# Expert spreading in pieces, and a projection whose last two tiles go half by half, on one Trainium2 core

## The chip, the cores and the metric

The kernel runs on one core of a Trainium2 chip, as one launch. The metric is the device time in microseconds (us). The kernel before takes 1773.11 us, the median of three runs.

## The reference

A sequence of 512 tokens of width 1024 (and a context of 256) goes through two transformer layers. The first has a token mixer with differential attention and gated recurrences, then a feed-forward of 16 experts in which each expert chooses 64 tokens. The second is a gated delta net and an MLP of width 4096. All is float32. What the change touches is the end of the first layer:

```python
y_lat, y_ctx = token_mixer(...)                      # ends in the product with w_out
x_lat = x_lat + gt1 * rmsnorm(y_lat, norm_post_mix[l])
h_lat = modulate(rmsnorm(x_lat, norm_pre_ffn[l]), sh2, sc2)
f_lat = expert_choice_ffn(h_lat, w_router[l], w_gate[l], w_up[l], w_down[l])
x_lat = x_lat + gt2 * rmsnorm(f_lat, norm_post_ffn[l])
```

In `expert_choice_ffn` the router's softmax gives each token an affinity to each expert; each expert takes the 64 tokens of highest affinity, computes `(silu(h @ w_gate) * (h @ w_up)) @ w_down` on them, scaled by the affinity, and the results are added back to their tokens.

## The kernel before

The program is written by hand for each engine: TensorE (PE) for matmuls, ScalarE (ACT), VectorE (DVE), GpSimd (POOL), and SyncE (SP), whose queue issues the transfers. Semaphores order the engines; within an engine the order of the program holds, and a wait stops all that is behind it on that engine. A stage is a block of such programs, and all engines meet at its end.

**Weights and their slots.** Weights come in slabs of 2 MB (2048 KB). `stream` (L227) issues one transfer per slab, in order, and `freed` names the semaphore that says that the slab before in the same slot is used. The experts' slabs are numbered 0 to 95 here (`S_EXP` + n): two each for gate, up and down, in the order of `EXPERT_SLABS`, so 12 for a pair of experts. They go through eight slots in the order of `EXPERT_SLOTS`, and slab 8 has a place of its own that is used once. Slots 0 to 3 are the ring that other stages share, 4 to 7 lie in memory that other stages use for something else: slot 4 over `mixT`, slot 6 over the router's weights and `mixT_lo`, slot 7 over the tiles of `x`. In the stage before, ring slots 2 and 3 hold the leading parts of the two halves of w_out, slots 0 and 1 the low parts. Slab n + 8 can be loaded when slab n is used (from slab 9 on).

**`mix_and_project` (L1202).** Gated outputs of attention and recurrence, 512 tokens in four tiles t of 128, are turned (`turn_mix`), split into a leading and a low part (ACT `mix_leading`, DVE `mix_rest`), and multiplied with w_out, in two halves of 512 columns. One product is `product_hi` and `product_lo` (24 matmuls), and its result lies in bank 2t + half. When it is complete, `n.ready` counts up. `norm_steps` then has, for each tile: ACT squares of both halves (`act_first`), DVE's gate and add to x (`dve_gate`, `dve_add`), ACT's second squares (`act_second`), DVE's `dve_second`, PE's `n.turn`, the copies of ACT and DVE that apply the modulation (`take`), and PE's `logits` and `folded` for the router. ACT's order for tile t is

```python
mix_leading(t + 1); take(t - 1); n.act_first(act, t); take_parts(t - 1); n.act_second(act, t)
```

and DVE's is `mix_rest(t + 1)`, `take(t - 1)`, `dve_gate(t)`, `dve_add(t)`, `dve_second(t)`. PE's order is the one written out in the diff below. SP saves each tile of x to DRAM (`x_spill`).

**`route` (L1549).** Softmax of the logits, eight rounds of top-8 search on DVE, and the place of each token in each expert's list. SP waits until x is saved, and loads further slabs.

**`experts` (L1696).** For a pair of experts, `gather` collects the chosen tokens by matmuls with a one-hot matrix into `xin`. For each expert e: `up_product` for gate and up (two slabs each, eight matmuls of 512 columns per slab in the program), `turn_hidden(e - 1)`, `down_product(e - 1)`. The outputs of a pair, split in a leading and a low part `m.y`, are spread back to all tokens by `spread_pair`: eight pieces q (four tiles, two halves), two matmuls each, into banks 0 and 1 in turn; DVE (`add_pair`, L1925) adds each to `expert_sum`. The last pair is spread by the tail (`output_norms`), which also needs x, read back from DRAM (L1765, `x_back`), before its first add (L1135, L1138).

## Time and profile before

| | |
|---|---|
| median of three runs | 1773.11 us (1770.38 to 1774.16) |
| profiled execution, span from first to last instruction | 1772.7 us |
| PE busy | 1646.5 us, 93% |
| PE weight loads | 1186.8 us, 67% |
| DVE busy | 755.4 us, 43% |
| ACT busy | 547.1 us, 31% |
| DMA | 323.32 MB, mean 182 GB/s |
| mean granted clock of PE | 0.974 |

The profile is of one execution. PE is the matmul engine, PEld its weight loads, SPq the queue of SP, which issues the transfers; L1794 is line 1794 of the kernel. A granted clock of 1.0 is 2.4 GHz, 0.5 is 1.2 GHz. The profile gives no other time of the profiled execution than its span. The projection lies from about 455 to 535 us, the router's search up to 554 us, the experts up to about 1011 us, the norm and turns behind them up to about 1048 us.

### The profile page before, as it was taken

Reading aid. Unit: us, or ns where it says so; the run is one execution under the profiler, and the core shown is the slowest. Engines: PE = TensorE matmul, PEld = TensorE weight load, DVE = VectorE, ACT = ScalarE, POOL = GpSimd, SP = SyncE. Lnnn points to the kernel's source line nnn. Section 1 sums busy time; section 2 is a strip of 40 time slices with the busy share of each in tenths; the row PEclk is TensorE's granted clock in tenths of the full one; section 3 lists DMA queues with packets and bytes.
Section 4 is the critical chain, followed back from the end, with each engine's and each line's share of the span. In section 5 each row is a group of like instructions: output and inputs, shape, how many; then the busy total and the mean of one; then the engine's idle time right before and its main releaser. Section 6 shows DMA issues by size and latency. Waiting matters only on the chain. (4 is left out here: it accounts for less than half of the span.)

```text
span 1772.7 us, 25242 instructions
## 1 busy us (share of the span) xinstructions
PE 1646.5 (93%) x10830; PEld 1186.8 (67%) x10830; DVE 755.4 (43%) x1145; ACT 547.1 (31%) x982; POOL 113.8 (6%) x96
## 2 busy tenths in 40 slices
PE   4999998989885999999999979999989999999998
PEld 1777887767763443444434368887777888888886
DVE  3424223879744122122221386754537633333333
ACT  3311222752441111111011243324466332313142
POOL 0011000000000000000000002211230020101010
PEclk9999999998996999999999989999999999999999
DMA  9211211127229999999999942210002162222201
GB/s 362 91 48 48 95 48 49 47 89 295 94 112 369 417 430 426 431 429 431 430 430 429 415 153 95 95 48 1 4 4 84 45 228 95 95 96 94 95 1 48
DMA packets 64839, 323.32 MB, mean 182 GB/s; under 512 B 6396, under 2 KB 10828, under 8 KB 50008
## 3 DMA queue, kind: packets, MB, share of 16 engines
q1 hardware_dynamic: 64728, 321.71, 45.5%
q8 instruction: 86, 1.41, 0.3%
q14 instruction: 25, 0.20, 0.0%
HBM read 315.41 MB, written 6.29 MB: 181 GB/s over the span
## 5 line engine op out<-in xcount | busy, mean ns | idle before, releaser
L1794 PE MATMUL bank<-ring,xinT 128*64 128x512 f32 x544 | 120.0, 594 | 1.7 <-ACT slot_affinity L1872 1.7
L618 DVE TENSOR_TENSOR in_w_lo<-ring,in_w_hi 128x1024 fp32r<-128x1024 f32 x32 | 42.8, 1336 | 172.5 <-ACT in_w_hi L580 172.5
L3116 DVE TENSOR_TENSOR mlp_w_lo<-ring,mlp_w_hi 128x1024 fp32r<-128x1024 f32 x60 | 74.1, 1235 | 84.3 <-ACT mlp_w_hi L3061 84.3
L1794 PE MATMUL bank<-expert_slab,xinT 128*64 128x512 f32 x480 | 106.0, 594 | 0.0
L257 PE MATMUL bank<-h4T_hi,mlp_w_hi 128*128 128x512 f32 (+1 forms) x288 | 105.5, 366 | 0.3 <-PEq L2811 0.3
L257 PE MATMUL bank<-h4T_lo,mlp_w_hi 128*128 128x512 f32 (+1 forms) x288 | 105.3, 366 | 0.0
L257 PE MATMUL bank<-h4T_hi,mlp_w_lo 128*128 128x512 f32 (+1 forms) x288 | 105.3, 365 | 0.0
L3061 ACT ACTIVATE mlp_w_hi<-ring 128x1024 fp32r<-128x1024 f32 x60 | 63.4, 1056 | 117.6 <-PE bank L257 117.6
L257 PE MATMUL bank<-mlp_w_hi,up_hi 128*128 128x512 f32 x256 | 99.6, 389 | 0.0
L257 PE MATMUL bank<-mlp_w_lo,up_hi 128*128 128x512 f32 x256 | 99.6, 389 | 0.0
L257 PE MATMUL bank<-mlp_w_hi,up_lo 128*128 128x512 f32 x256 | 99.6, 389 | 0.0
L257 PE MATMUL bank<-hT_hi,in_w_hi 128*128 128x512 f32 (+1 forms) x256 | 95.0, 371 | 1.8 <-ACT v L610 1.8
L580 ACT ACTIVATE in_w_hi<-ring 128x1024 fp32r<-128x1024 f32 x32 | 33.9, 1058 | 190.0 <-PE bank L257 177.4
L257 PE MATMUL bank<-hT_hi,in_w_lo 128*128 128x512 f32 (+1 forms) x256 | 90.7, 354 | 0.0
L257 PE MATMUL bank<-hT_lo,in_w_hi 128*128 128x512 f32 (+1 forms) x256 | 90.3, 353 | 0.0
L1794 PEld LDWEIGHTS bank<-ring,xinT 128*64 128x64 f32 x544 | 39.0, 137 | 75.3 <-issue 75.3
L1794 PEld LDWEIGHTS bank<-expert_slab,xinT 128*64 128x64 f32 x480 | 34.5, 137 | 64.6 <-issue 64.6
L3136 DVE TENSOR_TENSOR up_lo<-mlp_relu,up_hi 128x512 fp32r<-128x512 f32 x32 | 22.1, 692 | 119.3 <-ACT up_hi L3075 119.3
L1814 PE MATMUL bank<-expert_slab,expert_hiddenT 128*64 128x512 f32 x304 | 67.2, 594 | 0.0
L1954 DVE TENSOR_TENSOR expert_out_lo<-bank,expert_out_hi 64x512 fp32r<-64x512 f32 x32 | 22.0, 688 | 100.8 <-ACT expert_out_hi L1895 100.3
L1895 ACT ACTIVATE expert_out_hi<-bank 64x512 fp32r<-64x512 f32 x32 | 18.9, 591 | 147.9 <-PE bank L1814 147.5
L1777 PEld LDWEIGHTS bank<-onehot,xn 128*128 128x128 f32 x512 | 59.5, 197 | 7.1 <-issue 5.7
(467 smaller groups left out, 3466.5 us busy)
## 6 DMA issues: line engine op xcount, KB each, us to landing
expert_slab<-w_down SPq DMA_DIRECT2D x19, 2048.0 KB, 20.6
ring<-w_gate SPq DMA_DIRECT2D x18, 2048.0 KB, 16.7
ring<-w_up SPq DMA_DIRECT2D x16, 2048.0 KB, 19.1
expert_slab<-w_up SPq DMA_DIRECT2D x16, 2048.0 KB, 18.5
ring<-mlp_w SPq DMA_DIRECT2D x15, 2048.0 KB, 8.3
expert_slab<-w_gate SPq DMA_DIRECT2D x14, 2048.0 KB, 15.5
ring<-w_down SPq DMA_DIRECT2D x13, 2048.0 KB, 19.3
ring<-w_ada SPq DMA_DIRECT2D x12, 2048.0 KB, 10.3
```

The costliest lines, as they stand in the source:

```text
L257: mm = pe.matmul(out, x, y, start=(start and i == 0), stop=(stop and i == 2))
L580: act.activation(shaped(bufs[q % NB][0], by_rows), slab_part(m, s, i, by_rows), ACT.Copy).then_inc(w_hi, 1)
L618: dve.tensor_tensor(lo, slab_part(m, s, i, by_rows), hi, ALU.subtract).then_inc(w_lo, 1)
L1777: mm = pe.matmul(bank[:, k // 4, (k % 4) * P:(k % 4 + 1) * P], m.xn2[:, t, k * P:(k + 1) * P], m.onehot[:, t, :], start=(t == 0), stop=(t ...
L1794: mm = pe.matmul(bank[half * H:(half + 1) * H, b, :], xin[:, 4 * r + k, (e % 2) * H:(e % 2 + 1) * H], expert_slab(m, s)[:, k, half * COLS: ...
L1814: mm = pe.matmul(bank[half * H:(half + 1) * H, 7, :], hidT[:, k, r * H:(r + 1) * H], expert_slab(m, s)[:, k, half * COLS:(half + 1) * COLS ...
L1895: act.activation(m.y[0][r * H:(r + 1) * H, half * COLS:(half + 1) * COLS], bank[half * H:(half + 1) * H, 7, :], ACT.Copy).then_inc(y_hi, 1)
L1954: dve.tensor_tensor(m.y[1][dst], bank[half * H:(half + 1) * H, 7, :], m.y[0][dst], ALU.subtract).then_inc(y_lo, 1)
L3061: act.activation(shaped(bufs[q % NB][0], n is not None), slab_part(m, s, i, n is not None), ACT.Copy).then_inc(w_hi, 1)
L3116: dve.tensor_tensor(lo, slab_part(m, s, i, n is not None), hi, ALU.subtract).then_inc(w_lo, 1)
L3136: dve.tensor_tensor(up[1][:, u % KD, :], sq[:, u % 2, :], up[0][:, u % KD, :], ALU.subtract).then_inc(up_lo, 1)
```

## The change

The change has three parts. (1) In `experts`, `spread_pair` becomes `spread_piece`, one piece at a time, which `up_product` issues between its steps: for odd e from 3 on, pieces 0 to 5 after steps 2 to 7 of the gate product and pieces 6 and 7 after the first two steps of the up product. (2) The order of the slots changes, slabs 0 and 1 are issued in `mix_and_project` after product (3, 0), slabs 2, 3 and 4 after the last product, and the spills of tiles 2 and 3 after them. (3) PE's order in `mix_and_project` puts the first halves of tiles 2 and 3 behind each other, then their second halves; `PRODUCTS` is the order in which products are complete, and ACT waits by it.

```diff
-EXPERT_SLOTS = (3, 0, 1, 7, 4, 5, 6, 2)
+EXPERT_SLOTS = (2, 0, 3, 1, 4, 5, 6, 7)
...
+    def ready_by(t, i):
+        return (order.index((t, i)) if order else 2 * t + i) + 1
...
     def act_first(act, t):
         for i in range(2):
-            act.wait_ge(n.ready, 2 * t + i + 1)
+            act.wait_ge(n.ready, ready_by(t, i))
...
+PRODUCTS = ((0, 0), (0, 1), (1, 0), (1, 1), (2, 0), (3, 0), (2, 1), (3, 1))
...
             stream(sp, m, I, S_EXP + 5, S_EXP + 6)
-            for t in range(TT - 1):
+            def spill(t):
                 sp.wait_ge(n.added, t + 1)
                 sp.dma_start(m.x_spill[:, t, :], m.x[:, t, :]).then_inc(m.x_kept, 16)
+
+            spill(0)
+            sp.wait_ge(n.ready, PRODUCTS.index((3, 0)) + 1)
+            stream(sp, m, I, S_EXP, S_EXP + 2)
+            spill(1)
             sp.wait_ge(n.ready, 2 * TT)
-            stream(sp, m, I, S_EXP, S_EXP + 1)
-            stream(sp, m, I, S_EXP + 1, S_EXP + 3, lambda s: (n.ready, 2 * TT))
-            sp.wait_ge(n.added, TT)
-            sp.dma_start(m.x_spill[:, TT - 1, :], m.x[:, TT - 1, :]).then_inc(m.x_kept, 16)
+            stream(sp, m, I, S_EXP + 2, S_EXP + 5)
+            for t in range(2, TT):
+                spill(t)
...
             pe.wait_ge(gated_out, TT)
-            for t in range(1, TT):
-                product_hi(t, 0)
-                product_lo(t, 0)
-                if t + 1 < TT:
-                    if t + 1 == TT - 1:
-                        pe.wait_ge(mod_ready, 2)
-                    turn_mix(t + 1)
-                if t >= 2:
-                    folded(t - 2)
-                n.turn(pe, t - 1)
-                product_hi(t, 1)
-                product_lo(t, 1)
-                logits(t - 1)
-            folded(TT - 2)
-            n.turn(pe, TT - 1)
-            logits(TT - 1)
-            folded(TT - 1)
+            product_hi(1, 0)
+            product_lo(1, 0)
+            turn_mix(2)
+            n.turn(pe, 0)
+            product_hi(1, 1)
+            product_lo(1, 1)
+            logits(0)
+            pe.wait_ge(mod_ready, 2)
+            turn_mix(3)
+            pe.wait_ge(mix_lo, 6)
+            product_hi(2, 0)
+            product_lo(2, 0)
+            folded(0)
+            pe.wait_ge(mix_lo, 8)
+            product_hi(3, 0)
+            product_lo(3, 0)
+            n.turn(pe, 1)
+            product_hi(2, 1)
+            product_lo(2, 1)
+            logits(1)
+            product_hi(3, 1)
+            product_lo(3, 1)
+            folded(1)
+            n.turn(pe, 2)
+            logits(2)
+            folded(2)
+            n.turn(pe, 3)
+            logits(3)
+            folded(3)
...
             sp.wait_ge(m.x_kept, 16 * TT)
-            stream(sp, m, I, S_EXP + 3, S_EXP + 5)
             stream(sp, m, I, S_EXP + 6, S_EXP + 9)
...
-            def up_product(e, name, b, part_ready, ready):
+            def up_product(e, name, b, part_ready, ready, between=()):
+                pieces = iter(between)
...
-                    mm.then_inc(ready if r else part_ready, 1)
+                        if k == 3:
+                            mm.then_inc(ready if r else part_ready, 1)
+                        piece = next(pieces, None)
+                        if piece is not None:
+                            spread_piece(*piece)
...
+            def spread_piece(i, q):
+                t, n = divmod(q, 2)
+                if q == 0:
+                    pe.wait_ge(spread_ready, i + 1)
+                    pe.wait_ge(y_lo, 4 * (i + 1))
+                if q >= 2:
+                    pe.wait_ge(summed, NS * i + q - 1)
+                for part in range(2):
+                    mm = pe.matmul(bank[:, q % 2, :], m.spread[:, i % 2, t * P:(t + 1) * P],
+                                   m.y[part][:, n * COLS:(n + 1) * COLS], start=(part == 0), stop=(part == 1))
+                mm.then_inc(spread_out, 1)
...
-                    up_product(e, "g", 2 + 2 * (e % 2), g_half, g_ready)
-                    if e % 2 and e >= 3:
-                        spread_pair((e - 3) // 2)
+                    spread = [((e - 3) // 2, q) for q in range(NS)] if e % 2 and e >= 3 else []
+                    up_product(e, "g", 2 + 2 * (e % 2), g_half, g_ready, [None, None] + spread[:6])
...
-                    up_product(e, "u", 3 + 2 * (e % 2), u_half, u_ready)
+                    up_product(e, "u", 3 + 2 * (e % 2), u_half, u_ready, spread[6:])
```

## Rows read from the trace of the kernel before

**Rows 1.** The page's slices, 40 of 44.3 us, digits are tenths.

```profile
DMA  9211211127229999999999942210002162222201
```

**Rows 2.** Windows: length, busy us of each engine, then PEclk, DMA share, GB/s.

```profile
365.00:380.00 15.00, 11.06 (x119) 9.38 (x117) 6.54 (x12) 8.22 (x19) 1.29 (x2) 1.00 0.01 2
...
525.00:530.00 5.00, 1.43 (x7) 1.46 (x8) 1.39 (x3) 2.96 (x5) 0.00 (x0) 0.78 0.96 408
530.00:535.00 5.00, 2.19 (x21) 1.26 (x19) 1.81 (x6) 2.08 (x6) 0.00 (x0) 0.50 1.02 436
...
570.00:575.00 5.00, 5.00 (x26) 1.94 (x23) 0.41 (x1) 0.60 (x1) 0.00 (x0) 1.00 0.77 261
...
760.00:800.00 40.00, 40.00 (x224) 18.99 (x222) 6.55 (x11) 4.91 (x14) 0.00 (x0) 1.00 1.01 431
```

**Rows 3.** Timeline of SP's queue: start, us, line, transfer, count.

```profile
522.60 1.09 SPq L227 DMA_DIRECT2D ring<-w_gate  x2
...
542.43 0.33 SPq L227 DMA_DIRECT2D expert_slab<-w_up  x1
...
570.52 0.33 SPq L227 DMA_DIRECT2D ring<-w_down  x1
...
721.56 3.76 SPq L227 DMA_DIRECT2D ring<-w_gate  x2
...
778.60 3.76 SPq L227 DMA_DIRECT2D expert_slab<-w_gate  x2
...
999.24 5.38 SPq L1765 DMA_DIRECT2D x<-x_spill  x1
```

**Rows 4.** Us to landing, for issues at 610.88, 664.51, 949.74, 974.5, 999.24.

```profile
ring<-w_gate SPq DMA_DIRECT2D x1, 2048.0 KB, 8.0
...
expert_slab<-w_gate SPq DMA_DIRECT2D x1, 2048.0 KB, 9.1
...
ring<-w_gate SPq DMA_DIRECT2D x1, 2048.0 KB, 19.0
...
expert_slab<-w_down SPq DMA_DIRECT2D x1, 2048.0 KB, 28.3
...
x<-x_spill SPq DMA_DIRECT2D x1, 2048.0 KB, 19.2
```

**Rows 5.** PE's waits 600 to 1020 (us, times, longest), and DVE's timeline.

```profile
PE bank L1827 <- DVE expert_sum L1925: 4.1, 18, 0.3
...
1018.48 0.16 DVE L1135 RECIPROCAL out_stats<-out_stats 128x1 f32<-128x1 f32 x1 [2.71 <-DMA x<-x_spill]
```

**Rows 6.** PE's timeline: first slabs, around one pair's spreading, last down product.

```profile
566.83 10.52 PE L1794 MATMUL bank<-ring,xinT 128*64 128x512 f32 x48 [1.67 <-ACT slot_affinity L1872]
...
689.07 7.04 PE L1794 MATMUL bank<-expert_slab,xinT 128*64 128x512 f32 x32
696.03 0.50 PE L1827 MATMUL bank<-expert_out_hi,spread 128*128 128x512 f32 x1
...
701.75 0.49 PE L1802 MATMUL bank<-table,expert_hidden 128*128 128x128 f32 x3
...
1003.70 7.09 PE L1814 MATMUL bank<-expert_slab,expert_hiddenT 128*64 128x512 f32 x32
```

**Rows 7.** Timeline of the projection's last tiles: PE, ACT and DVE.

```profile
502.53 1.08 ACT L1382 ACTIVATE mixT<-bank 128x512 fp32r<-128x512 f32 x2 [0.87 <-PE bank L1281]
...
503.16 1.29 DVE L1452 TENSOR_TENSOR mixT_lo<-bank,mixT 128x512 fp32r<-128x512 f32 x2 [1.96 <-ACT mixT L1382]
...
515.92 1.07 PE L1157 MATMUL bank<-table,xn 128*128 128x128 f32 x8
...
517.97 0.61 ACT L1108 ACTIVATE xn<-bank 128x512 f32<-128x512 f32 x1
...
522.60 0.60 ACT L1108 ACTIVATE xn<-bank 128x512 f32<-128x512 f32 x1 [3.93 <-PE bank L1306]
...
528.57 1.94 PE L1157 MATMUL bank<-table,xn 128*128 128x128 f32 x8 [4.15 <-ACT xn L1120]
```

More of the change, by code:

```diff
@@ L1079, in _, with norm_steps @@
                                near[i * B:(i + 1) * B], ACT.Copy)
-def norm_steps(m, tag, x, xn, st, gate=None, gated=None, weight=None, quarters=False):
+def norm_steps(m, tag, x, xn, st, gate=None, gated=None, weight=None, quarters=False, order=None):
     bank = m.bank
@@ L1234, in mix_and_project @@
     st = m.arena("out1_stats", [P, 8, TT], 102)
-    n = norm_steps(m, "out1", m.x, m.xn2, st, m.gate1, lambda t: gated[:, t % 2, :], quarters=True)
+    n = norm_steps(m, "out1", m.x, m.xn2, st, m.gate1, lambda t: gated[:, t % 2, :], quarters=True, order=PRODUCTS)
     h_act, h_dve = m.sem("h2_by_act"), m.sem("h2_by_dve")
@@ L1817, in down_product @@
                     mm.then_inc(y_ready if r else y_half, 1)
-            def spread_pair(i):
-                pe.wait_ge(spread_ready, i + 1)
-                pe.wait_ge(y_lo, 4 * (i + 1))
-                for q in range(NS):
-                    t, n = divmod(q, 2)
-                    if q >= 2:
-                        pe.wait_ge(summed, NS * i + q - 1)
-                    for part in range(2):
-                        mm = pe.matmul(bank[:, q % 2, :], m.spread[:, i % 2, t * P:(t + 1) * P],
-                                       m.y[part][:, n * COLS:(n + 1) * COLS], start=(part == 0), stop=(part == 1))
-                    mm.then_inc(spread_out, 1)
+            def spread_piece(i, q):
[9 more added lines that the diff above has]
+                mm.then_inc(spread_out, 1)
             gather(0)
```

## The prediction

> **What bounds the kernel now.** I read the page's slices first, then windows over the two stages that the change touches, then SP's queue with the landing times, then the waits. In the slices of the experts (554 to 1011 us) the DMA engines stand at nine tenths or more [rows 1], and a window there says it finer: PE busy all of 40 us, and DMA share 1.01 at 431 GB/s [rows 2]. Two things are full side by side, so the question is which one is ahead.
>
> PE sets the pace in the middle. From 600 us on its matmuls wait only for DVE's adds, 4.1 us in 18 times, never for a slab [rows 5]; and SP's issues, each released by PE's use of the slab eight places earlier, repeat every 57.05 us, for a pair of experts (721.56, 778.60) [rows 3]. The DMA engines are slower than that: slab 28, issued at 664.51, lands 9.1 later at 673.6, slab 88, issued at 949.74, lands 19.0 later at 968.7 [rows 4]. That is 295.1 us for 60 slabs, 4.92 us each, 59.0 us for the twelve of a pair. From issue to landing it takes 8.0 us at slab 17 and 28.3 us at slab 95 [rows 4]: a queue that grows. PE never meets it because it starts far behind. It uses slab 28 at 689.07 [rows 6], 15.5 us after its landing, and slab 88 five pairs later, at 974.3, 5.6 us after.
>
> At the end of the stage the norm's first add needs x, read back from DRAM. It is issued at 999.24 and lands at 1018.4, and DVE has then waited 2.71 us for it [rows 3 to 5]. The second norm, the turns and the next projection hang on that add in DVE's order. So the stage ends when one queue of transfers ends: slabs 17 to 95, two slabs of the next weight, x. Its start is PE's: slab 17 lands 8.0 us after its issue at 610.88, not 9 to 28 like those queued behind others. Between the landings of slabs 17 (618.9) and 28 (673.6) lie 54.7 us for 11 slabs, against 54.1 at 4.92: one hole of 0.6 us [rows 4]. Behind it there is none.
>
> **Part 1, the spreading in pieces.** Before, 16 matmuls stand in one block from 696.03 to 701.75, 5.72 us, held up by DVE's adds. PE's slab matmuls of the same 512 columns take 7.04 us for 32, 0.22 each [rows 6], so unhindered the 16 take 3.5. In pieces they stand between steps of 7.04 / 8 = 0.88 us, which gives DVE 1.3 us for an add that takes it under 0.72 (eight in 5.72), so the adds hold up nothing. A change between the two kinds of matmul 16 times a pair is not in this trace: it costs nothing at best, and at worst brings each matmul to 0.29 (1.1 us a pair in all). The saving is 1.1 to 2.2 us; I take 2.0, the end nearest the slab rows, seven times: 14 us of PE (8 to 15).
>
> What does the path get of it? A pair on PE becomes 55.05 us against DMA's 59.0. The 15.5 us of cushion go at 4 us a pair, and from slab 70 to 75 on, near 890 us, PE waits for slabs and runs at DMA's pace. Of 14 us the end keeps only the closed hole before slab 28, because PE frees slab 20 after its first spread: **-0.6 us**. Without any saving on PE the hole stays: 0.
>
> **Part 2, expert slabs put there first.** Before, slabs 0 to 2 go out from 522.60, and 3, 4, 6, 7, 8 from 542.43, behind the spills [rows 3]. After, 0 and 1 go out behind product (3, 0), 2 to 4 behind the last product, 6 to 8 in the router's stage. The spill of tile 2 moves behind slabs 2 to 4 in SP's queue, so with tile 3's it lands a spill's time later (512 KB, a quarter of 4.92 = 1.2 us), and slabs 6 to 8 go out near 543.6 and land by some 562. PE wants slab 0 only at 566.83 [rows 6], behind router, search and gather, which read no slab. And slab 9 has no place to go before slab 0 is used (issue at 570.52) [rows 3]. The two slabs that come earlier buy an idle queue from 562 us on, where now only a dip of the DMA share to 0.77 shows [rows 2]. Worth: **0**; if slabs were late for PE's first use it would be a loss, but 5 us are free. By the new slots x needs slab 88 used, not 92, and the second next weight 91, not 89; both go into a queue that is 19 us deep or more [rows 4], so neither counts.
>
> **Part 3, the order of PE's products.** Product (3, 0) now comes right behind (2, 0) and waits for tile 3's low part. ACT converts it 0.87 us earlier than now, since it no longer waits for PE's turn (502.53 less 0.87), so DVE's part, which ends at 503.16 + 1.29, ends at 503.6 [rows 7]. A product takes 5.76 us (from the end of turn(2), 516.74, to 522.5), a turn 0.82, logits 0.6. So 503.7 + 5.76 + 0.82 (turn 1) + 5.76 + 0.6 + 5.76 = 522.4: the last product ends as now. It is what stands behind it that gets late. Turn(2) and the copies of tile 2 lay under product (3, 1). Product (2, 1) now ends at 516.0, and from first square to turn a tile needs 5.97 us (522.60, 528.57) [rows 7], so turn(2) comes behind the last product and folded(1), at 522.6. In ACT's order the copies of tile 2 stand ahead of both squares of tile 3: now the first square starts 2.05 us after turn(2) starts (515.92, 517.97) and the second can follow 0.65 later. So the second starts at 522.6 + 2.05 + 0.65 = 525.3 instead of 522.60, and DVE's gate of the first half, which slips too, adds 0.1: **+2.8 us**. Nothing covers it: PE idles 4.15 us before turn(3) [rows 7], and router, search, gather and first slab follow from there. All of it reaches the queue's start. Bounds: +1.2 if PE's clock holds through turn(3) and the router (1.94 us at 0.5 against 1.07 at 1.0, 1.6 with the router's matmuls in proportion) [rows 2, 7]; +4.9 if the last product slips by the 1.3 us of DVE's subtractions and DVE's copies of tile 2, behind the turn's second half, hold its gate 0.8 more.
>
> **Sum.** +2.8 - 0.6 + 0 = +2.2 us. The profiled execution spans 1772.7 us, and nothing is shown around the span; the median, 1773.11, is 0.4 above it. That gives 1774.9 for the span and **1775.3 us** for the median.
>
> **A rule against the change.** While PE waits for slabs it works 3.5 of 4.92 us, 71 per cent. From 365 to 380 us it was busy 11.06 of 15, 74 per cent, at a granted clock of 1.00, the 2.4 GHz level; it went to 0.50, 1.2 GHz, in the idle 4.15 us and after (0.78 in 525 to 530, 0.50 in 530 to 535) [rows 2, 7]. I take no loss. The Trainium skill, "TensorE: Matmul & The Clock Gate", section "HAM oscillation — how this bites in real kernels", describes a kernel whose short bursts each wait for a slice's DMA and then run cold every time; by it the sum would be that of the rival on the clock. There the waits are longer than the work, here shorter, and the row at 74 per cent sides with no loss.
>
> **Rivals.**
> - *PE is the bound* (faster). If transfers went faster when asked earlier, -14 + 2.8 = -11 us, 1762. For it: PE has no idle time, and the wait for x is only 2.71 us. Against: the slab's 4.92 us is the same while the queue grows from 9 to 28 us [rows 4], at 431 GB/s [rows 2]. The skill's "DMA: Bandwidth & Descriptors", section "Where 436 GB/s comes from", puts the ceiling of the ports at 435 GB/s, and the trace agrees. 0.09.
> - *The early slabs count*, two of 4.92: -9.8 + 2.2 = -7.6, 1765.5. It needs slab 9 before slab 0 is used, against its slot. 0.04.
> - *The clock holds in tile 3's chain*: +1.2 - 0.6, 1773.7. 0.15.
> - *The clock falls while PE waits for slabs* (slower). A slab at 1.2 GHz takes 7.0 us. With the last n slabs cold PE ends 1.4 + 2.1 n us later than warm. Warm it ends 3.5 behind slab 95's landing (974.5 + 28.3 + 2.2), at 1008.5; DVE wants x 5.0 behind PE's end (1010.8, 1015.8 now) [rows 5, 6] and gets it at 1020.6, so 7.1 are free. It decides from three slabs on; with six, 14.0 - 7.1 + 2.2 = +9.1, 1782. 0.06.
> - *The reordered projection costs more*: +4.9 - 0.6, 1777.4, to 1779 with the runs' spread. 0.09.
> - *As forecast*, 1772.5 to 1778: 0.57.
>
> **Numbers.** About 0.2% (3.5 us) is what a measurement of this kernel can tell from no change. Faster by more: the first two, 0.13, and 0.02 for the runs' spread: 0.15. Slower by more: 0.06, 0.07 of the fifth, 0.09 of the forecast's upper edge: 0.22. Same: 0.63. The range leaves out the first two and the clock's fall, 0.19: 1770 (the lowest run now) to 1779.
>
> **What will show it.** The second square of tile 3 at 525.3 and the first slab matmul near 569.6 (part 3). Slabs 0 and 1 issued near 509.5 and the DMA engines idle from about 562 to 575 (part 2). Slab 28 landing near 675.8; no block of spread matmuls; PE waiting for slabs from about 890 us, at clock 1.0; x landing near 1020.6 with DVE's wait grown (part 1). I am wrong if x lands before 1018, if the first slab matmul is no later than now, or if the clock row drops between 890 and 1010.

## The result, and the profile after

After the change: 1778.95 us, median of 5 runs (1777.92 to 1781.33). Before, with the runs taken beside it: 1773.45 us, median of 5 (1770.38 to 1774.16). The ratio is 1.0034 with a 95% interval of 1.0021 to 1.0046. So the kernel became slower by 4 to 8 us. The time lies inside the predicted range, but above the bound of 0.2% within which "same" was forecast, and 3.7 us above the predicted 1775.3.

The profiled execution of after spans 1776.8 us against 1772.7. The two executions already differ upstream of the change, so I measure every later event from the start of the projection's first transfer (453.04 us before, 451.29 after). Differences of such distances are what "later" means below.

| event | distance before | after | later by |
|---|---|---|---|
| second square of tile 3 starts | 69.56 | 71.87 | 2.3 |
| first slab matmul starts | 113.79 | 117.13 | 3.3 |
| slab 9 issued (slab 0 used) | 117.48 | 122.26 | 4.8 |
| slab 28 landed | 220.6 | 226.3 | 5.7 |
| x landed | 565.40 | 571.19 | 5.8 |
| next stage's first transfer | 595.19 | 601.89 | 6.7 |

With the 1.75 us that the anchor itself is earlier and 0.85 us given back in the rest of the program, 6.7 is the 4.1 us between the spans. The whole loss arises in three places: between the projection and slab 9 (4.8), between slab 9 and x (1.0, of it 0.9 before slab 28 lands), and in the norm behind the experts (0.9). From the landing of slab 28 to that of x it takes the same: 344.8 us before, 344.9 after. The 1.0 between slab 9 and x is the least certain of the three. In eight kernels (before and, of the experiments, e1, e3, e4, e7, e8, e9 and e10) slab 28 goes out the same 93.98 or 93.99 us behind slab 9, and still x lands anywhere between 446.8 (e3) and 448.7 us (e8) behind it; before has 447.9, after 448.9. Of the 1.0, only the 0.55 us by which slab 28 goes out later is tied to the change.

The page's slices of after: in 40 slices, the clock granted to TensorE and the busy share of the DMA engines, in tenths.

```profile
PEclk9999999999996999999999989999999999999999
DMA  9211211027356999999999942210002162222201
```

They look like those of before [rows 1]; a loss of 0.3% is not seen at that grain. SP's queue shows parts 1 and 2 of the change: start, us, line, transfer, count.

```profile
507.78 0.81 SPq L227 DMA_DIRECT2D ring<-w_gate  x2
...
573.55 0.33 SPq L227 DMA_DIRECT2D ring<-w_down  x1
...
725.68 0.33 SPq L227 DMA_DIRECT2D expert_slab<-w_gate  x1
...
783.28 0.33 SPq L227 DMA_DIRECT2D ring<-w_gate  x1
```

Slabs 0 and 1 go out at 507.78 (predicted near 509.5, from an anchor 1.75 later: 0.03 off). Slab 9 goes out at 573.55, because it waits for slab 0's use. The last two rows are the same issue one pair of experts apart: 57.60 us. Before it was 57.05 [rows 3], predicted was 55.05.

The landing times of after, for the issues at 668.08 (slab 28) and 1003.18 (x).

```profile
ring<-w_gate SPq DMA_DIRECT2D x1, 2048.0 KB, 9.5
...
x<-x_spill SPq DMA_DIRECT2D x1, 2048.0 KB, 19.3
```

They answer to the 9.1 and 19.2 of [rows 4]: the queue in front of slab 28 and of x is as deep as it was.

PE's and DVE's timelines of after, around the end of the experts.

```profile
1010.59 7.09 PE L1841 MATMUL bank<-expert_slab,expert_hiddenT 128*64 128x512 f32 x32
```

```profile
1022.58 0.15 DVE L1138 RECIPROCAL out_stats<-out_stats 128x1 f32<-128x1 f32 x1
```

PE ends its last down product at 1017.68, 6.9 us later than before [rows 6] and 8.6 by the distances: the 4.8 of slab 9 and 3.8 more. x lands at 1022.48, 4.0 later and 5.8 by the distances. So the 2.71 us that DVE had waited for x [rows 5] are gone: DVE's own work behind PE's last product ends at 1022.58, when x is just there, and its row names no wait. PE's chain has caught up with the queue. The prediction had it the other way round, with that wait grown.

### The profile page after: what moved, and what is told of

Its sections match the earlier page's. It is cut to its first block and busy times, and to the rows that moved or that the text cites. A ratio compares the mean times of both kernels' runs of the same rounds, so it can differ in the third digit from the quotient of the medians.

```text
span 1776.8 us, 25242 instructions
## 1 busy us (share of the span) xinstructions
PE 1651.7 (93%) x10830; PEld 1179.7 (66%) x10830; DVE 758.3 (43%) x1145; ACT 547.0 (31%) x982; POOL 113.7 (6%) x96
## 5 line engine op out<-in xcount | busy, mean ns | idle before, releaser
L1817 PE MATMUL bank<-ring,xinT 128*64 128x512 f32 x544 | 127.8, 605 | 1.7 <-ACT slot_affinity L1898 1.7
L1817 PE MATMUL bank<-expert_slab,xinT 128*64 128x512 f32 x480 | 111.4, 598 | 0.0
## 6 DMA issues: line engine op xcount, KB each, us to landing
ring<-w_ada SPq DMA_DIRECT2D x12, 2048.0 KB, 10.1
```

The costliest lines, as they stand in the source:

```text
L1817: mm = pe.matmul(bank[half * H:(half + 1) * H, b, :], xin[:, 4 * r + k, (e % 2) * H:(e % 2 + 1) * H], expert_slab(m, s)[:, k, half * COLS: ...
```

## The experiments

All times and ratios are against the kernel before on the same chip; 0.1% is 1.77 us. The brackets are 95% intervals. "Order" is part 3, "slabs" part 2, "pieces" part 1.

### The change without the pieces: e1_block_again

The kernel after, with spread_pair and its call taken back from before:

```
-  up_product(e, "g", 2 + 2 * (e % 2), g_half, g_ready, [None, None] + spread[:6])
+  up_product(e, "g", 2 + 2 * (e % 2), g_half, g_ready)
+  if e % 2 and e >= 3:
+      spread_pair((e - 3) // 2)
```

> The changed kernel with part 1 undone: the spreading is one block again, the products' order and the early slabs stay. Theory A (what the profile after suggests): a piece between slab steps costs 0.82 us where one in the block costs 0.72, so the block gives 0.1 x 8 x 7 = 4 to 6 us of PE back; PE's pair returns from 57.60 to 57.05 us, x decides the end again, and what stays is the later start of the slab queue, 2.3 us from the order alone, up to 4.8 if PE's clock is also lower at the first slab: 1775.8 to 1778. Theory B (the one of the prediction, the queue alone decides): the spreading does not matter, and this kernel takes as long as the changed one, 1779. Theory C (the pieces are all of it): as before, 1773.5.

Measured: 1777.32 us (9 runs), ratio 1.0026 [1.0014, 1.0037]. Most of the loss is there without the pieces.

### The pieces alone: e2_pieces_only

The kernel before, with spread_piece and its calls from after; slots and order untouched.

```
-  up_product(e, "g", 2 + 2 * (e % 2), g_half, g_ready)
-  if e % 2 and e >= 3:
-      spread_pair((e - 3) // 2)
+  spread = [((e - 3) // 2, q) for q in range(NS)] if e % 2 and e >= 3 else []
+  up_product(e, "g", 2 + 2 * (e % 2), g_half, g_ready, [None, None] + spread[:6])
...
+  up_product(e, "u", 3 + 2 * (e % 2), u_half, u_ready, spread[6:])
```

> The kernel before with part 1 alone. Theory A: PE's pair 57.60 us, the last down product ends 3.9 us later (1014.7), 2.7 of which DVE's wait for x swallows, so +1.1 us and up to +1.7 if the hole before slab 28 grows with it: 1774.6 to 1775.2. Theory B: within 0.6 us of before, with a PE pair near 55. Theory C, the pieces are all of the loss: 1779.

Measured: 1777.40 us (11 runs), ratio 1.0021 [1.0012, 1.0030]: the pieces alone cost 3.7 us (2.1 to 5.3), where I had predicted a gain of 0.6 and expected, after seeing the result, a loss of some 1.5. Here are rows of PE, PEld and DVE of the kernel after in one stretch of pieces.

```profile
696.99 0.50 PE L1854 MATMUL bank<-expert_out_hi,spread 128*128 128x512 f32 x1
...
697.33 0.40 PE L1854 MATMUL bank<-expert_out_lo,spread 128*128 128x512 f32 x1
...
697.65 1.08 PE L1817 MATMUL bank<-expert_slab,xinT 128*64 128x512 f32 x4
697.76 0.69 DVE L1951 TENSOR_TENSOR expert_sum<-expert_sum,bank 128x512 f32<-128x512 f32 x1 [0.98 <-PE bank L1854]
698.66 0.19 PEld L1854 LDWEIGHTS bank<-expert_out_hi,spread 128*128 128x128 f32 x1 [0.81 <-DVE expert_sum L1951]
698.66 0.50 PE L1854 MATMUL bank<-expert_out_hi,spread 128*128 128x512 f32 x1
```

From piece to piece it is 1.67 us (696.99 to 698.66). The four slab matmuls between them take 7.04 / 32 x 4 = 0.88 by [rows 6], or 0.86 by the spacing inside a product. That leaves 0.81 us for a piece of two matmuls, 0.41 each, and 6.5 us for eight, against 5.72 in the block. (The pairs differ by only 0.55 us, 57.60 against 57.05: the block is entered and left once too, which its 5.72 us do not count.) The fourth and fifth row also teach a caution: the LDWEIGHTS names DVE's sum as what it waited for, but a piece only needs the sum of two pieces ago, and the one before this piece (697.76) is the next one's condition, not this one's. The releaser that such a row names is inferred, and here it points to an engine that was on time.

In this kernel's profile x lands 1.5 us later than before and the next stage starts 2.8 later. PE ends its last down product 3.9 us later behind slab 9 than before, and DVE's wait for x is gone here too. So a slower PE was paid for once its 2.7 us of slack were used up.

### The order alone: e3_order_only

e1 with the slots and SP's issues of before: only the order of the products and PE's written-out sequence stay.

```
-EXPERT_SLOTS = (2, 0, 3, 1, 4, 5, 6, 7)
+EXPERT_SLOTS = (3, 0, 1, 7, 4, 5, 6, 2)
```

> The kernel before with part 3 alone (products' order; spreading in a block, slots and slab issues as before). Theory A: the second square of tile 3 comes 2.3 us later against the stage's start, the stream of slabs 9 and on starts as much later: +2.3 us, +4.8 if the clock is low at the first slab as in the changed kernel: 1775.8 to 1778. Rival: the order's loss is covered and this kernel stays at 1773.5; then the early slabs or the pieces made it.

Measured: 1777.08 us (12 runs), ratio 1.0020 [1.0009, 1.0030]. The second square of tile 3 is 71.89 behind the anchor, 2.3 later than before, as in after. PE's rows of the gather and of the first slab product in this kernel:

```profile
552.01 10.20 PE L1796 MATMUL bank<-onehot,xn 128*128 128x128 f32 x64 [1.31 <-DVE onehot L1923]
...
565.10 10.28 PE L1813 MATMUL bank<-ring,xinT 128*64 128x512 f32 x40 [1.67 <-ACT slot_affinity L1891]
```

The gather takes 10.20 us where before's takes 9.16 (554.78), and slab 9 goes out at 570.27, 5.17 us behind the first slab matmul, where before's goes out 3.69 behind (566.83 in [rows 6], 570.52 in [rows 3]). The next experiments show what that is.

### The early slabs alone: e4_slabs_only

```
-EXPERT_SLOTS = (3, 0, 1, 7, 4, 5, 6, 2)
+EXPERT_SLOTS = (2, 0, 3, 1, 4, 5, 6, 7)
...
+            sp.wait_ge(n.ready, 2 * TT - 1)
+            stream(sp, m, I, S_EXP, S_EXP + 2)
             sp.wait_ge(n.ready, 2 * TT)
+            stream(sp, m, I, S_EXP + 2, S_EXP + 5)
```

> The kernel before with part 2 alone, as far as the old order allows: the new slots, slabs 0 and 1 behind product (3, 0), 2 to 4 behind the last product, spills of tiles 2 and 3 behind them. Theory A and the prediction: 0 (1773.5), since slab 9 waits for PE's first use whatever lies before; DMA engines idle from about 562 to 573 us. Rival: with the queue running ahead the stage gains up to two slabs, 9.8 us; or the x_kept wait comes later and costs 1.2 us.

Measured: 1772.55 us (11 runs), ratio 0.9998 [0.9987, 1.0009]. A window of this kernel: length, busy us of PE, PEld, DVE, ACT, POOL with their counts, granted clock, DMA share, GB/s.

```profile
564.00:570.00 6.00, 4.46 (x22) 1.94 (x24) 0.65 (x2) 2.49 (x7) 0.00 (x0) 1.00 0.05 20
```

From 564 us on the DMA engines are all but idle (a share of 0.05) until slab 9, issued at 569.22, and the time is that of before. This is what was predicted for part 2.

### Two pieces at a time: e5_two_at_a_time

e2 with the eight pieces in four groups of two:

```
-  up_product(..., [None, None] + spread[:6])
+  up_product(..., [(), (), (), spread[0:2], (), spread[2:4], (), spread[4:6]])
-  up_product(..., spread[6:])
+  up_product(..., [(), spread[6:]])
```

> The kernel before with part 1 in another form: pieces two at a time, in four gaps instead of eight. Theory A (each change from slab matmuls to spread matmuls and back costs about 0.4 us, whatever stands between): four changes less, 8 x 0.43 + 4 x 0.4 = 5.0 us a pair against 6.5 in eight gaps and 5.7 in the block, so PE's pair comes to about 56.2 us, and the time to before's, 1773, x deciding. Rival D (it is the wait for DVE's adds that makes a piece dear, as the waits' row names DVE): two pieces behind each other wait more, not less, and the pair is 57.6 us or over, 1776 to 1777.

Measured: 1772.08 us (10 runs), ratio 0.9997 [0.9988, 1.0007]. PE's rows of this kernel:

```profile
689.65 0.50 PE L1831 MATMUL bank<-expert_out_hi,spread 128*128 128x512 f32 x1
689.99 0.40 PE L1831 MATMUL bank<-expert_out_lo,spread 128*128 128x512 f32 x1
690.23 0.39 PE L1831 MATMUL bank<-expert_out_hi,spread 128*128 128x512 f32 x1
690.45 0.40 PE L1831 MATMUL bank<-expert_out_lo,spread 128*128 128x512 f32 x1
690.78 1.94 PE L1795 MATMUL bank<-expert_slab,xinT 128*64 128x512 f32 x8
692.65 0.50 PE L1831 MATMUL bank<-expert_out_hi,spread 128*128 128x512 f32 x1
```

A group comes every 3.00 us, with eight slab matmuls of 0.214 between: 1.29 us for two pieces, not 2 x 0.81. Two prices explain both kernels: a piece streams in 1.29 - 0.81 = 0.48 us (0.24 per matmul), and each trip from the slab matmuls to the spreading and back costs 0.34 us, however many pieces it holds. In this kernel DVE has two sums to make per group, in the same room, and nothing gets slower. So it isn't DVE. It isn't the semaphores either: a group's second piece has its wait too from the second group on, and its first matmul starts 0.23 us behind the one ahead. The pair of experts takes 56.20 us, x lands 1.6 us sooner behind slab 9 than before, and PE ends its last down product at 1002.7, which is 5.3 us sooner than before by the distances. The time does not change.

### The pieces in another number format: e6_pieces_f32

e2 with both operands of spread_piece read as f32 instead of fp32r:

```
-  m.spread[:, i % 2, t * P:(t + 1) * P], m.y[part][:, n * COLS:(n + 1) * COLS]
+  m.spread[:, i % 2, t * P:(t + 1) * P].bitcast(F32), m.y[part][:, n * COLS:(n + 1) * COLS].bitcast(F32)
```

> Part 1 alone, with the pieces' operands read as float32 instead of float32r, as the slab products' are. A piece has twice the passes then (0.86 us of streaming instead of 0.43). Theory E (the 0.4 us is the change of number format): step and piece repeat every 0.86 + 0.86 = 1.7 to 1.8 us, with no gap left. Theory F (it is the 128-column weight load that the change of stationary operand leaves bare): the 0.4 us stays, 2.1 us. One look: the time is not the point.

Measured: 1845.23 us, one run.

```profile
703.08 1.13 PE L1832 MATMUL bank<-expert_out_hi,spread 128*128 128x512 f32 x2
704.04 1.02 PE L1832 MATMUL bank<-expert_out_lo,spread 128*128 128x512 f32 x2
704.99 1.08 PE L1795 MATMUL bank<-expert_slab,xinT 128*64 128x512 f32 x4
706.00 1.13 PE L1832 MATMUL bank<-expert_out_hi,spread 128*128 128x512 f32 x2
```

My expectation took the f32 matmul for half as dear as it is: one takes two records and some 0.87 us (13.04 us for the 15 unread ones of e10, below, at full clock), so its numbers do not decide anything. The spacing of the starts does. In e5 a group of four fp32r matmuls starts its second 0.34 us behind the first, and the slabs 0.33 behind the fourth, where the ones inside are 0.24 and 0.22 apart: 0.10 and 0.09 more. The eight slab matmuls then need 1.87 instead of 1.71: 0.16 more. Here the first f32 matmul takes 0.96 and the second 0.95, 0.09 and 0.08 more than 0.87, and the four slab matmuls 1.01 instead of 0.86: 0.15 more. The trip costs 0.32 us with the formats alike, 0.34 with them different, and it is spread over the same three places. So the change of format is not what costs.

The trace of before narrows it further, because it has changes of several sorts, and between neighbours of different size the weight load's row (LDWEIGHTS) starts late. Rows of PE and PEld of before:

```profile
695.08 1.03 PE L1794 MATMUL bank<-expert_slab,xinT 128*64 128x512 f32 x4
...
695.08 0.14 PEld L1794 LDWEIGHTS bank<-expert_slab,xinT 128*64 128x64 f32 x2 [0.28 <-issue]
696.03 0.19 PEld L1827 LDWEIGHTS bank<-expert_out_hi,spread 128*128 128x128 f32 x1 [0.81 <-issue]
...
701.52 0.59 PEld L1802 LDWEIGHTS bank<-table,expert_hidden 128*128 128x128 f32 x4
702.28 0.20 PEld L1794 LDWEIGHTS bank<-expert_slab,xinT 128*64 128x64 f32 x4 [0.17 <-issue]
```

The loads at 695.08 belong to the slab matmuls that start 0.43 us later: they lie under the matmuls ahead. The load for the first spread matmul does not; it starts at 696.03 with its own matmul, which comes 0.52 us behind the start of the last slab matmuls instead of 0.43. From 600 to 990 us this holds for all 20 changes from slab matmuls (64 stationary columns) to matmuls with 128: spreading, turns or gather. Back, from the turns to a slab product (as at 702.28), the load is late 14 times of 14, and the first slab matmul comes 0.09 us later than the turns' spacing has it. Where the size stays, nothing is lost: from a down product to a slab product or back 0.42 us, 21 times, and from the last spread matmul to the turns (701.52 for 701.75 in [rows 6]) 0.23 us, 7 times, though number format and kind of work change there. A late load also follows a wait: in the block, a piece that DVE's sums held up has 0.34 us between its two matmuls as well. Among the changes without a wait, then, the price goes with the change between 64 and 128 stationary columns. The 64-column matmuls also stand in twos, one on each half of the bank's partitions, and whether the columns or that pairing makes the price wasn't isolated.

### Squares of tile 3 first: e7_squares_first

e1, with ACT's squares and DVE's gate and add of tile 3 ahead of the copies of tile 2, and folded(2) behind turn(3) on PE:

```
+                if t == TT - 1:
+                    n.act_first(act, t)
                 if t:
                     take(t - 1)
-                n.act_first(act, t)
+                if t < TT - 1:
+                    n.act_first(act, t)
...
             logits(2)
-            folded(2)
             n.turn(pe, 3)
+            folded(2)
```

> The changed kernel with the block spreading (as the first experiment), and in ACT's and DVE's order the squares, gate and add of tile 3 ahead of the copies of tile 2; folded(2) behind turn(3). Theory A: the 2.3 us of the order are these copies, so the second square of tile 3 comes 69.6 us after the stage's first transfer as before, not 71.9, and turn(3) with it; the stream of slab 9 starts as before if the clock does the same as before: 1773.5, against 1777.3 of the first experiment. Rival: something else in the new order makes the stage late (the wait for tile 3's low part, the spills) and the time stays at 1777.

Measured: 1773.76 us (11 runs), ratio 1.0003 [0.9994, 1.0011]. ACT's and PE's rows:

```profile
521.50 0.60 ACT L1111 ACTIVATE xn<-bank 128x512 f32<-128x512 f32 x1
```

```profile
527.50 1.94 PE L1160 MATMUL bank<-table,xn 128*128 128x128 f32 x8 [0.63 <-ACT xn L1123]
```

The second square is 69.32 us behind the anchor, as before. Where the copies of tile 2 stand in ACT's and DVE's order is the whole of part 3's loss, as far as the runs can tell; PE's new order in itself costs nothing that they show. folded(2) was moved as well, but it stands behind the squares and can't have brought them forward.

### PE kept busy: e8_warm, e9_warm_front, e10_order_warm

To see how much TensorE's clock has to do with it, matmuls that nobody reads were put into PE's idle time. e8 is the kernel before with 20 of 512 columns in the router:

```
             mm.then_inc(aff_turned, 1)
+            for _ in range(20):
+                pe.matmul(bank[:, 4, :], m.ident, m.table[:, 0:4 * P], start=True, stop=True)
```

> The kernel before with twenty matmuls of 512 columns that nobody reads, on PE in the router's search, where it stands idle before the gather. Theory G (PE's clock at the gather is part of the path to slab 9): the gather takes 7.4 instead of 9.2 us, slab 9 is issued 1.7 us earlier and x lands as much earlier: 1771.0 to 1771.7. Rival: the search and gather are late anyway, or PE's extra work delays the turns of the places: 1773 or more.

Measured: 1777.31 us (6 runs), ratio 1.0027 [1.0015, 1.0038].

```profile
535.67 19.36 PE L1564 MATMUL bank<-table 128*128 128x512 f32 x40
554.97 0.42 PE L1567 MATMUL bank<-table,place 16*128 16x16 f32 x4
556.70 7.41 PE L1779 MATMUL bank<-onehot,xn 128*128 128x128 f32 x64 [1.31 <-DVE onehot L1906]
...
567.01 8.35 PE L1796 MATMUL bank<-ring,xinT 128*64 128x512 f32 x30 [1.67 <-ACT slot_affinity L1874]
```

The gather at full clock takes 7.41 us, so 9.16 to 10.2 are gathers that began at 0.50. But the unread matmuls, 0.97 us each over the stretch, ended at 554.97 and held up the placing. The gather starts 4.0 us later than before by the distances. And the clock, 1.00 up to 567, falls again just as the first slab product starts, as the windows show:

```profile
567.00:569.00 2.00, 1.99 (x6) 0.87 (x8) 0.00 (x0) 1.05 (x1) 0.00 (x0) 0.52 0.55 225
569.00:571.00 2.00, 2.00 (x8) 0.64 (x6) 0.00 (x0) 0.00 (x0) 0.00 (x0) 0.63 0.01 2
```

Here slab 9 goes out 5.38 us behind the first slab matmul. So the 5.1 to 5.4 us of after, e1, e3 and e8 are first slabs at half clock, and the 3.7 of before, e2, e4, e5, e7 are at full clock.

e9 is the kernel before with fewer: 3 ahead of turn(3), 2 and 15 in the router, 6 of 128 columns behind the gather. e10 is the same in e3.

```
             folded(TT - 2)
+            for _ in range(3):
+                pe.matmul(bank[:, 4, 0:512], m.ident, m.table[:, 0:512], start=True, stop=True)
             n.turn(pe, TT - 1)
...
             gather(0)
+            for _ in range(6):
+                pe.matmul(bank[:, 7, 0:128], m.ident, m.table[:, 0:128], start=True, stop=True)
```

> The kernel before with idle stretches of PE filled, in better measure than in the run before: 3 unread matmuls of 512 columns ahead of turn(3), 2 and 15 in the router's stage, 6 of 128 columns between the first gather and the first slab. They take 0.86 us each at 1.0 and 0.97 or more at 0.5. Theory G (the clock at turn(3), router, gather and first slab is on the path to slab 9): turn(3) 1.1 instead of 1.9 us, gather 7.4 instead of 9.2, slab 9 issued about 3 us earlier against the stage's first transfer (114.5, not 117.5), x as much earlier: 1770 us. Rival: the clock does not hold through the gaps that are left and nothing changes (1773), or the fillers delay what follows (over 1774).

> The products' order alone (spreading in a block, old slab issues) with the same fillers. If half of this order's loss was PE's clock (gather 10.2 instead of 9.2 to 9.6 us and first slab 5.1 instead of 3.7), then the fillers take that away, and only the 2.3 us of the late squares stay against the fillers' kernel with the old order: ratio of the two 1.0013. If the order costs the same 4 us with the clock held, the clock was chance, and the two differ by 4.

Measured: e9 1773.57 us (12 runs), ratio 1.0001 [0.9990, 1.0012]; e10 1775.16 us (12 runs), ratio 1.0008 [0.9997, 1.0019]. PE's rows of e10:

```profile
555.80 10.35 PE L1802 MATMUL bank<-onehot,xn 128*128 128x128 f32 x64 [1.31 <-DVE onehot L1931]
...
569.05 6.23 PE L1819 MATMUL bank<-ring,xinT 128*64 128x512 f32 x28 [0.23 <-ACT slot_affinity L1899]
```

With the first slab's clock held (slab 9 goes out 3.68 us behind its first matmul) the order's loss falls from 0.20% to 0.08%, with an interval from -0.03 to 0.19%, and slab 9 is 2.2 us later than in e9. The two intervals overlap, so the times alone do not prove the fall. The gather, though, still took 10.35 us: the clock fell at 555, when PE had been idle for the place search (2.24 us) and was idle for the one-hot (1.31). In e9 it fell at the same place, and the gather took 9.04 us where 7.4 had been expected. PE kept busy here buys nothing: e9 stands where before stands.

### What mends it: e12_both_mended, and e11_best

e12 is e7 with two pieces at a time: the order, the early slabs and the pieces of the change, each without its loss. e11 is e12 with the unread matmuls of e9 and five more in the norm behind the experts:

```
+        keep(0, 3)
         n.turn(pe, 0)
+        keep(1, 2)
         n.turn(pe, 1)
```

> What the runs point to, together: the new order with tile 3's squares ahead of tile 2's copies, early slabs, pieces two at a time, the fillers, and fillers in the norm behind the experts as well (3 ahead of turn(0), 2 ahead of turn(1)). PE's side of the experts is 4 to 5 us shorter, which the queue hides; the fillers bring slab 9 and x 3 us earlier, those in the tail up to 2 us more: 1768 to 1770.

> The changed kernel with its two losses mended and no fillers: squares, gate and add of tile 3 ahead of tile 2's copies, and pieces two at a time; early slabs and the products' order stay. Theory A: both losses are named, so it is back at the kernel before, 1772 to 1773.5, and not faster, although PE's pair of experts takes 56.4 us instead of 57.05: the queue of slabs hides that. If something of the change's loss were still unnamed, it would stay above 1775. If PE's shorter pair counted, it would come to 1768.5.

Measured: e12 1772.10 us (11 runs), ratio 0.9994 [0.9985, 1.0003]. e11 1776.55 us (12 runs), ratio 1.0017 [1.0006, 1.0028]. In e11 turn(3), which starts at 530.95, had to wait for its own fillers, the unread matmuls ahead of it. They ran at half clock, 1.68 us each:

```profile
526.07 5.04 PE L1390 MATMUL bank<-table 128*128 128x512 f32 x6
```

That made slab 9 1.1 us later than in e12, and x came 2.0 later still behind slab 9. As much lies between the two kernels when slab 17 lands: it is issued 40.4 us behind slab 9 in all kernels and lands 49.7 to 50.2 behind it in e9, e10 and e11 (50.0), but 48.0 (e12) to 48.7 in the others. Those three share both the fillers and the chip they ran on, and which of the two it is stays open. The fillers in the norm won nothing: from x's landing to the next stage it takes 30.9 us. SP's queue of e12, the same issue in two successive pairs:

```profile
720.28 0.33 SPq L227 DMA_DIRECT2D expert_slab<-w_gate  x1
...
776.48 0.33 SPq L227 DMA_DIRECT2D ring<-w_gate  x1
```

```profile
1017.38 0.16 DVE L1138 RECIPROCAL out_stats<-out_stats 128x1 f32<-128x1 f32 x1 [3.34 <-DMA x<-x_spill]
```

A pair takes 56.20 us, DVE waits 3.34 us for x again, and x lands 1.1 us sooner from the anchor than before. The median is 0.7 us under before's, within what the runs can tell from nothing. Nothing here beats the kernel before.

## Why the prediction was partly wrong, step by step

**What bounds the kernel: right for the kernel before, and for a faster PE.** The queue of transfers from slab 28 to x took 344.8 us before, 344.9 in after. In e5 PE is 5.3 us sooner done and the time is the same. That also rules out the rival "PE is the bound". In after and e2 it is no longer the queue alone: PE's chain ends level with x.

Two steps failed. One is the price of a piece in part 1. The other is that the sum has no term for the clock behind the late squares: that went in only as a gain. The first does not explain the result by itself, since e1, with the pieces undone, is still 0.26% slower.

**Part 1, the price of a piece: wrong, the first step that failed.** The prediction said "at worst brings each matmul to 0.29" and took 2.0 us off each pair. It bounded the change between the two kinds of matmul by rows in which each kind runs by itself, and held that 16 changes a pair were not in the trace. That is so, but one change of each direction per pair was, at the start of the block and behind the turns that follow it, and matmul by matmul its whole price can be read there: 0.09 us ahead of the first spread matmul and 0.10 behind it, 0.09 ahead of the first slab matmul and 0.05 behind it, 0.33 in all. Measured in after is 0.41 per matmul: 0.24 to stream and 0.34 us for each trip from one kind to the other and back. A pair costs 57.60 us, +0.55 where -2.0 stood. In SP's queue of the kernels with the block (before, e1, e3, e4, e7, e9) slab 28 goes out 93.98 or 93.99 us behind slab 9, in after and e2 94.53, in e5 and e12 93.13. So the hole before slab 28 did not close (-0.6 predicted) but grew by 0.55 us at the issue; in the one pair of profiles slab 28 landed 0.9 us later behind slab 9. Further on, seven pairs of +0.55 made PE's last product 3.9 us later than the block would. That used up what DVE had waited for x, and PE never waited for a slab: the predicted wait from 890 us on is absent, and the rival in which the clock falls in such waits was not put to the test. A window of after has no idle time of PE:

```profile
890.00:1010.00 120.00, 120.00 (x592) 49.08 (x591) 27.85 (x43) 16.08 (x37) 0.00 (x0) 1.00 1.01 426
```

With 0.34 us for the trip, the Trainium skill can be weighed against it: "TensorE: Matmul & The Clock Gate", section "Step-by-step: what each phase is for", says that the next tile's weights load while the present tile's matmul runs. By that the trip would be free and the pieces would have gained some 2 us a pair (an estimate: 16 matmuls of 0.24 us for a block of 5.72). The traces agree where the stationary operand keeps its size and nothing is waited for. At each change between 64 and 128 columns the load's row starts with its own matmul (698.66 in after, 696.03 and 702.28 in before), and the trip costs 0.34 us, so here the measurement decides.

**Part 2: right.** Slabs 0 and 1 at the predicted place, the DMA engines idle from about 561 to 573.5 us, slab 9 bound to slab 0's use. Predicted worth 0, measured by e4 0.4 us faster (2.3 faster to 1.6 slower).

**Part 3: the mechanism right, and behind it the second step that failed.** The term for the squares was +2.8, and the runs give +2.3. Product (3, 0) starts as predicted: at 501.90 (first row), which is 503.65 on before's clock, after a stall of 0.46 us for the low part. The half microsecond too much is in small terms behind it: turn(2) starts at 520.54 (522.3 instead of 522.6), the second square follows the first by 0.56 us instead of 0.65, and the 0.1 for DVE's gate isn't seen (turn(3) starts 2.4 later). In one timeline of PE in after:

```profile
501.90 2.13 PE L1307 MATMUL bank<-out_w_hi,mixT 128*128 128x512 f32 x8 [0.46 <-DVE mixT_lo L1475]
...
555.40 10.13 PE L1799 MATMUL bank<-onehot,xn 128*128 128x128 f32 x64 [1.31 <-DVE onehot L1930]
...
568.42 11.96 PE L1817 MATMUL bank<-ring,xinT 128*64 128x512 f32 x48 [1.67 <-ACT slot_affinity L1898]
```

What the sum had no term for lies behind it: the gather 1.0 us longer and the first slab 1.4 us longer. 2.3 + 1.0 + 1.4 = 4.7 of the 4.8 at slab 9. (Before's gather is on the short side: in e2, e4 and e5, with its order, it takes 9.5 to 9.6 us, and against these after's is 0.5 to 0.7 longer.) Windows of after tell it by the clock:

```profile
559.00:561.00 2.00, 2.00 (x11) 2.00 (x11) 0.00 (x0) 0.00 (x0) 0.00 (x0) 0.50 0.62 254
561.00:563.00 2.00, 2.00 (x19) 2.00 (x19) 0.00 (x0) 0.00 (x0) 0.00 (x0) 0.97 0.00 0
...
567.00:569.00 2.00, 0.58 (x2) 0.33 (x4) 0.53 (x1) 1.91 (x7) 0.00 (x0) 0.74 0.00 0
569.00:571.00 2.00, 2.00 (x6) 0.54 (x4) 0.00 (x0) 0.46 (x1) 0.00 (x0) 0.50 0.00 0
571.00:573.00 2.00, 2.00 (x12) 0.83 (x10) 0.00 (x0) 0.00 (x0) 0.00 (x0) 0.91 0.00 0
```

The clock rises to the 2.4 GHz level 5.7 us into the gather, where before it rose 3.7 us into it; it falls to 1.2 GHz in the idle time ahead of the first slab product and comes back at 571.4, so slab 9, which waits for slab 0, goes out 5.13 us behind the first slab matmul instead of 3.69. Before, the clock stood at 1.00 through that same gap and the product behind it:

```profile
567.00:569.00 2.00, 2.00 (x10) 0.72 (x9) 0.00 (x0) 0.87 (x1) 0.00 (x0) 1.00 0.93 397
```

I had let the clock in only as a gain (the rival in which it holds in tile 3's chain) and never as a loss behind it. The upper bound of +4.9 for the whole part happened to cover the sum, by another road. The section "HAM oscillation — how this bites in real kernels" of the same page of the Trainium skill, which the prediction weighed for the late experts, describes bursts of work shorter than the waits between them. It does not foretell this place: the wait ahead of the first slab is 1.67 us, with 8.6 us of work or more in front of it (e8; 11.3 in after), and yet in after, e1, e3 and e8 the clock fell there. In before, e2, e4, e5, e7 and e12, with gaps of the same length, it did not.

What stays open is why. In all four kernels with late squares (after, e1, e3, e10) the gather took 10.1 us or more, and in none of the ten others over 9.8. In the three of the four without unread matmuls the first slab ran at half clock, in the seven without late squares or unread matmuls it did not. PE's idle times around gather and first slab are the same in both groups (15.12, 1.31 and 1.67 us); they only begin later. One profile of each kernel is not enough to show that 2.3 us of delay are the cause, or by what they act. That the late squares cost the 2.4 us by way of the clock is therefore argued from these profiles, not shown.

**The tail: not in the sum.** From x's landing to the next stage's first transfer it is 29.8 us before and in e4, but 30.7 to 31.0 in after, e1, e2, e5, e8, e9, e11 and e12. In each of these the clock is back at 1.00 between 19.9 and 20.6 us behind x's landing, in before and e4 some 18. e3 and e7 (30.1 us) and e10 (30.3) lie between, with 18.6 to 19.1. A window of before and one of after, both beginning 17.5 us behind x:

```profile
1036.00:1040.00 4.00, 4.00 (x35) 4.00 (x34) 3.93 (x6) 2.67 (x4) 0.00 (x0) 0.96 0.10 43
```

```profile
1040.00:1043.00 3.00, 3.00 (x19) 3.00 (x19) 2.93 (x5) 0.89 (x1) 0.00 (x0) 0.60 0.00 0
```

This offsets part of what x lands sooner by in e5 and e12 (1.6 and 1.5 us behind slab 9). Of that gain some 0.8 us lie behind slab 28's landing, where e3, with the block, shows them too; so they can't be put down to the pieces. The later clock is also 1.3 of the 2.8 us by which the pieces alone made the next stage late in e2; the rest of the measured 3.7 is in no one row.

**The sum.** Predicted: +2.8 - 0.6 + 0 = +2.2. Measured in the profile: 4.8 (order: 2.3 by its mechanism, 2.4 by the clock) + 1.0 (pieces, in the queue) + 0.9 (tail) = 6.7, and 5.5 by the medians. The single parts add up to more (3.5 and 3.7 us) than the whole (6.0 by the ratio). The difference of 1.2 us is within the intervals, and it would fit that PE's lateness through the pieces and the queue's lateness through the order run side by side up to x. With both losses mended (e12) the change is worth nothing.

## What to carry to other kernels

Where two kinds of matmul alternate, count the changes of kind and price them by themselves; one change in a trace, read matmul by matmul with its weight load, gives the price. Here each trip cost 0.34 us against 0.24 us of work per matmul, so groups of two pieces won 1.4 us a pair over single ones and beat the block, too. When a chain is made later, follow it to the next place that runs near a change of the granted clock, and bound that on both sides: here 2.3 us of delay came with 2.4 us more of time behind it, at the low clock. And when PE and a queue are both full, making PE faster pays nothing, but making it slower does as soon as its slack (2.7 us of DVE's wait here) is used up.

## What the runs showed of the hardware that was not expected

- Going from matmuls with a stationary operand of 64 columns to ones with 128 and back costs 0.34 us at the full clock (0.32 with f32 on both sides, e6), though no engine is waited for. At each such change the weight load starts with its own matmul; between neighbours of one size, with no wait between them, it starts with the matmul ahead.
- An f32 matmul of 128x128 by 512 columns takes two records and 0.87 us at full clock (13.04 us for 15 in e10), 1.68 at half (5.04 for 3 in e11); the fp32r one takes 0.24 at full clock.
- The 64 matmuls of the gather take 7.4 us at full clock and 8.8 to 10.4 where they begin at half. Twenty unread matmuls to keep the clock up cost more in delay than they won.
